# Gate pieces, reciprocals and normalising rearranged in the windowed attention of a two-layer trunk

### Which function is being tuned?

```python
def softmax_with_sink(s, sink):
    mx = jnp.maximum(jnp.max(s, axis=-1, keepdims=True), sk)
    e = jnp.exp(s - mx)
    return e / (jnp.sum(e, axis=-1, keepdims=True) + jnp.exp(sk - mx))

def latent_layer(x, mod, ctx, lp, alpha):
    parts, gate = modulate_project(x, mod, w_in)
    qa, ka, va, za, qm, km, vm, om, gm, zm, qw, kw, vw, zw, g_merge = parts
    ...
    yw = merge_heads(attend_band(qw, kw, vw, ck_w, cv_w, sink))
    ...
    return merge_residual(x, (ya, ym, yw), (za, zm, zw), g_merge, gate, ...)

def merge_residual(x, ys, zs, g_merge, gate, w_branch, w_out, ln_g, ln_b, alpha):
    gates = jnp.split(jax.nn.sigmoid(g_merge), N_BRANCH, axis=-1)
    merged = sum(gb * ((yb * jax.nn.silu(zb)) @ w_branch[i])
                 for i, (yb, zb, gb) in enumerate(zip(ys, zs, gates)))
    h = alpha * x + gate * (merged @ w_out)
    return (layer_norm(h) * ln_g + ln_b).astype(x.dtype)
```

### Which lines change?

Branch C's first two gate pieces are loaded ahead of all modulation pieces, and Pool splits both after the first four sink columns. The modulation steps of layer 0 become 1, 3 to 14, 16 to 18, 20 to 22 and 24 to 28; layer 1's stay. One reciprocal in branch C covers two units, and VectorE scales a unit's probabilities two steps behind its maximum, no longer one. Pool makes the remainders of the first two of the four gated outputs, which VectorE made before.

```diff
-MOD_AT = ((*range(2, 8), *range(10, 28)), (2, 4, 6, 8, 10, 12, 14, 16))
-COLUMNS_SPLIT = ((6, 11), (9, 18))
+MOD_AT = ((1, *range(3, 15), 16, 17, 18, 20, 21, 22, 24, 25, 26, 27, 28), (2, 4, 6, 8, 10, 12, 14, 16))
...
-                for n, (ll, c) in enumerate(LATE_CHUNKS[l]):
-                    if n == 1:
-                        add((br, "G", 0), "in", KD, (COL_G + BRANCH[br] * D, HALF), part=(0,))
+                add((br, "G", 0), "in", KD, (COL_G + BRANCH[br] * D, HALF), part=(0, 1))
+                for ll, c in LATE_CHUNKS[l]:
                     add(("gmod", ll, c), "mod", KD, (c * HALF, HALF), of=ll)
-                    if n == 1:
-                        add((br, "G", 0), "in", KD, (COL_G + BRANCH[br] * D, HALF), part=(1,))
...
+            def y_lo(l, j):
+
+                pool.wait_ge(y_hi[l], T + j + 1)
+                pool.tensor_tensor(yT[:, 1, j, 0:HALF], ytmp[:, :], yT[:, 0, j, 0:HALF].bitcast(F32), ALU.subtract)\
+                    .then_inc(y_ready[l], 1)
+
             def branch_c(l):
 
-                g = pieces.at[l, ("C", "G", 0)]
-                a, b = COLUMNS_SPLIT[l]
                 edge_rows(l)
-                sink_columns(l, range(a))
-                split(g[0], (a, a + 1))
-                sink_columns(l, range(a + 2, b))
-                split(g[1], (b, b + 1))
-                sink_columns(l, range(b + 2, NL))
+                sink_columns(l, range(4))
+                for p in pieces.at[l, ("C", "G", 0)][0:2]:
+                    split(p)
+                sink_columns(l, range(4, 20))
+                y_lo(l, 0)
+                sink_columns(l, range(20, 28))
+                y_lo(l, 1)
+                sink_columns(l, range(28, NL))
...
                         if br == "C":
-                            dve.wait_ge(exp_done, l * NL + s + 1)
+                            if s % 2 == 0:
+                                dve.wait_ge(exp_done, l * NL + s + 2)
+                                step(dve.reciprocal(rden[:, s % 4:s % 4 + 2], lsum[:, s % 4:s % 4 + 2]))
                         else:
                             wait_done(dve, (br, "S", s))
-                        step(dve.reciprocal(rden[:, o], lsum[:, o]))
+                            step(dve.reciprocal(rden[:, o], lsum[:, o]))
...
-                        if 1 <= s < NL + 1:
-                            normalise(s - 1)
+                        lag = 1 if br == "A" else 2
+                        if 0 <= s - lag < NL:
+                            normalise(s - lag)
...
                         if 2 < v <= NL + 2 and (v - 2) % (2 * LT) == 0:
-                            y_lo((v - 2) // (2 * LT) - 1)
+                            j = (v - 2) // (2 * LT) - 1
+                            if br == "A" or j >= 2:
+                                y_lo(j)
```

More of the change, by code:

```diff
@@ L873, in sink_columns, with split @@
                     pool.tensor_copy(probs("C", s)[:, n:n + 1], sink[:, 1, h:h + 1]).then_inc(sink_column[l], 1)
-            def split(p, between=()):
+            def split(p):
                 nonlocal copies
@@ L884, in split @@
                     pool.tensor_copy(hi, raw[:, p % 3, :, 0:width]).then_inc(raw_hi, 1)
-                    sink_columns(here[0], between[0:1])
                     pool.wait_ge(raw_hi, copies)
                 for j in range(2):
-                    if j:
-                        sink_columns(here[0], between[1:2])
                     ins = pool.tensor_tensor(lo[:, j, :], raw[:, p % 3, j, 0:width], hi[:, j, :].bitcast(F32), ALU.subtract)
                 ins.then_inc(raw_used, 1)
+            def y_lo(l, j):
+                pool.wait_ge(y_hi[l], T + j + 1)
+                pool.tensor_tensor(yT[:, 1, j, 0:HALF], ytmp[:, :], yT[:, 0, j, 0:HALF].bitcast(F32), ALU.subtract)\
+                    .then_inc(y_ready[l], 1)
             def branch_c(l):
-                g = pieces.at[l, ("C", "G", 0)]
-                a, b = COLUMNS_SPLIT[l]
                 edge_rows(l)
-                sink_columns(l, range(a))
-                split(g[0], (a, a + 1))
-                sink_columns(l, range(a + 2, b))
-                split(g[1], (b, b + 1))
-                sink_columns(l, range(b + 2, NL))
+                sink_columns(l, range(4))
[6 more added lines that the diff above has]
+                sink_columns(l, range(28, NL))
             def splits(l, first, last):
```

### Where does the old version spend its time?

How to read it: one execution, slowest core, us unless ns; L and a number is a source line. 1 busy time by engine, 2 the same in 40 slices (tenths; PEclk the granted TensorE clock), 3 DMA queues, 4 the chain that set the end, 5 groups by cost and what they waited for, 6 DMA issues and landing times.

```text
span 1550.4 us, 22424 instructions
## 1 busy us (share of the span) xinstructions
PE 1513.6 (98%) x8995; PEld 1247.3 (80%) x8995; DVE 733.6 (47%) x1403; ACT 464.3 (30%) x1035; POOL 642.9 (41%) x573
## 2 busy tenths in 40 slices
PE   8999999999999999999999999999999999999997
PEld 6798788886788887788878977889768888778886
DVE  5596710646423333722497584126571136262257
ACT  1246710145410123411144485012661003232010
POOL 3551045711245453145773400556114554423562
PEclk9999999999999999999999999999999999999999
DMA  9420022327222222025431100222311221211421
GB/s 338 116 72 29 1 62 75 100 68 243 74 70 78 68 68 62 28 76 183 121 128 41 52 21 15 68 82 82 103 39 55 82 82 55 69 48 50 168 82 68
DMA packets 80486, 128.69 MB, mean 83 GB/s; under 512 B 16444, under 2 KB 29184, under 8 KB 80384
## 3 DMA queue, kind: packets, MB, share of 16 engines
q1 hardware_dynamic: 78144, 122.03, 24.8%
q10 hardware_dynamic: 2240, 5.24, 0.9%
HBM read 120.96 MB, written 6.30 MB: 82 GB/s over the span
## 4 chain that ended last, share of the span: by engine, by line
PE 82%; DVE 8%; POOL 3%; issue 2%; ACT 2%; DMA 2%; SPq 1%; POOLq 0%; DVEq 0%; ACTq 0%
PE pb L1067 55%; PE pb L1212 5%; PE pb L1336 4%; PE pb L1092 3%; PE pb L1287 3%; PE pb L1255 2%; PE pb L1011 1%; PE pb L1262 1%; PE pb L1517 1%; DMA raw<-in_w_in 1%; PE pb L1380 1%; DVE ks L2183 1%; POOL slot_T L890 1%; POOL wsp L890 1%; DMA stage<-in_w_mod 1%
## 5 line engine op out<-in xcount | busy, mean ns | idle before, releaser
L1067 PE MATMUL pb<-wsp,act_T 128*128 128x512 f32 x3048 | 713.3, 391 | 4.0 <-DVE act_T L2122 2.1
L1067 PEld LDWEIGHTS pb<-wsp,act_T 128*128 128x128 f32 x3048 | 568.1, 188 | 128.4 <-issue 7.1
L884 POOL CAST wsp<-raw 128x1024 fp32r<-128x1024 f32 x128 | 136.6, 1067 | 657.0 <-PE pb L1067 588.8
L890 POOL TENSOR_TENSOR wsp<-raw,wsp 128x512 fp32r<-128x512 f32 x268 | 360.3, 1365 | 9.9
L1067 PE MATMUL pb<-wsp,yT 128*128 128x512 f32 x720 | 165.7, 389 | 0.0
L1067 PEld LDWEIGHTS pb<-wsp,yT 128*128 128x128 f32 x720 | 135.0, 188 | 27.9
L2646 DVE SCALAR_TENSOR_TENSOR mt<-tg,pb 128x512 f32<-128x512 f32 x40 | 27.4, 685 | 216.6 <-PE pb L1067 215.8
L1948 ACT ACTIVATE tg<-pb 128x512 f32<-128x512 f32 x60 | 35.9, 599 | 275.9 <-PE pb L1067 275.9
L1287 PE MATMUL pb<-ident,pr 128*128 128x128 f32 x480 | 73.3, 273 | 2.7 <-ACT pT L1829 2.4
L2345 DVE TENSOR_SCALAR pr<-pr,rden 128x640 f32<-128x640 f32 (+2 forms) x128 | 70.4, 550 | 4.5
L2646 DVE SCALAR_TENSOR_TENSOR merged<-tg,pb 128x512 f32<-128x512 f32 x20 | 13.7, 687 | 119.9 <-PE pb L1067 119.9
(11 more groups left out here) (303 smaller groups left out, 1987.7 us busy)
## 6 DMA issues: line engine op xcount, KB each, us to landing
raw<-in_w_in SPq DMA_DIRECT2D x112, 512.0 KB, 3.5
raw<-in_w_mod SPq DMA_DIRECT2D x32, 512.0 KB, 4.5
raw<-in_w_branch SPq DMA_DIRECT2D x24, 512.0 KB, 3.6
raw<-in_w_out SPq DMA_DIRECT2D x16, 512.0 KB, 3.7
stage<-in_w_mod SPq DMA_DIRECT2D x28, 256.0 KB, 7.4
raw<-in_w_in SPq DMA_DIRECT2D x16, 256.0 KB, 5.1
xh<-in_x_sample SPq DMA_DIRECT2D x6, 512.0 KB, 6.0
out<-xh ACTq DMA_DIRECT2D x5, 512.0 KB, 2.9
```

What stands on the lines that cost most here:

```text
L884: pool.tensor_copy(hi, raw[:, p % 3, :, 0:width]).then_inc(raw_hi, 1)
L890: ins = pool.tensor_tensor(lo[:, j, :], raw[:, p % 3, j, 0:width], hi[:, j, :].bitcast(F32), ALU.subtract)
L1067: mm = pe.matmul(dst, lhs(a, k, t), w[:, wa, j, 0:width], start=(k == 0 and n == 0), stop=(i == count - 1 and j == 1 and n == 2))
```

### How long did it take before?

| | us |
|---|---|
| median of 3 runs | 1553.38 |
| lowest and highest | 1553.29, 1554.37 |
| the profiled execution's own time | 1553.07 |
| its span in the profile | 1550.4 |
| TensorE busy | 1513.6 (98%) |
| VectorE busy | 733.6 (47%) |
| ScalarE busy | 464.3 (30%) |
| Pool busy | 642.9 (41%) |

### Did it help?

The kernel needs nearly the same time, 0.39% more.

The kernel became slower: 1560.05 us (median of six runs, 1558.04 to 1561.14) against 1553.60 us for the kernel before, run beside it. The ratio is 1.0039, with a 95% interval of 1.0028 to 1.0049. The profiled execution took 1561.14 us, with a span of 1559.2 us.

What follows compares the result with a forecast made beforehand. The prediction took TensorE to bound the kernel: 1553.4 - 2 (stream) - 1.5 (VectorE's relief) + 1.2 (later normalisation) = 1551.1 us. It predicted 1551.0 us, range 1547.3 to 1555.2.

Steps and rivals of the forecast that it cites:

- the size of that stall: Branch C, mostly layer 1: TensorE stalls 0.1 us in some 12 odd steps without values or modulation, about 1.2 us.
- the loop: Branch C: VectorE's maximum and scaling, 1.17 us after the scores of s+2, precede transposes of s; TensorE has 1.09 us.
- The other side: Branch C: stall of 0.4 us in 24 steps, nothing back from the stream, 1557 us; chance of slower 0.10.
- The cover: Layer 0's branch C: odd steps mostly have a modulation piece to cover the stall; no separate size given.
- The stream: Layer 0's branch C: gate pieces first return half of TensorE's 4.4 us waits for modulation pieces, about 2 us.
- the reason that the prediction gave: Layer 0's branch C: gate pieces' weight slots free late, so first modulation pieces behind land late; only half comes back.
- The relief of VectorE: Branch C, each layer: 16 reciprocals and two remainders less, about 3.9 us; 1.5 us counts, from layer 1's wait.

### Why was the prediction wrong?

**The main cause: the scaling behind the maximum of two units on.** With a lag of two, VectorE's queue holds the maximum of unit s+2 ahead of the scaling of unit s, while TensorE's transposes of s come one step after the scores of s+2. So in each step the scores, the maximum, the scaling and the transposes must follow one another, and only one step's work of TensorE covers them. Before, the scaling stood behind the maximum of s+1, with a whole step more. With the lag of one and the single reciprocals put back, and all else of the change kept, the kernel took 1551.12 us in place of 1560.05; the lag and the pairs (one reciprocal for two units) put into the kernel before gave 1561.63 us. The change with a lag of two and single reciprocals took 1561.91 us. It differs from the kernel of 1551.12 us in the lag alone, so it is the lag that costs.

**The step that failed: the size of that stall.** The prediction saw the loop, set 1.17 us of VectorE against 1.09 us of TensorE in an odd step (one without values or modulation), and wrote 0.1 us in some 12 steps, 1.2 us in all. Measured, TensorE waited 9.5 us in 20 places, 6.4 us of it in 14 places of layer 1, or 0.46 us each in the mean. The stalls were 20 and not 12, and each was over four times as long. Two errors made it small, shown by one turn of the loop in the changed kernel. The larger: TensorE's 1.09 us was a sum of durations (0.49 for transposes, 0.60 for scores), but the scores started at 1138.09 us when the transposes from 1137.85 had 0.25 us still to run by their record, so the two took 0.79 us from the end of one score to the end of the next. The trace before had the same overlap: transposes started at 1137.97 us, ahead of the recorded end of the scores at 1138.13. The smaller: VectorE's chain with its handoffs, from the end of the scores to the start of the transposes, was 1.25 us and not 1.17. The difference of 1.25 and 0.79 is the wait measured in that turn, 0.46 us. The Trainium skill says this of matmuls in TensorE: Matmul & The Clock Gate, section "Step-by-step: what each phase is for": the drain of one matmul overlaps the fill of the next, so back-to-back ones are spaced more closely than each takes. The trace agrees: the scores start 0.24 us after transposes recorded as 0.49 us long.

**The other side was named, and held too unlikely.** The prediction's strongest way to the other side was a stall of 0.4 us in 24 steps, with nothing back from the stream, and it gave a slower kernel one chance in ten. That stall is 9.6 us, and 9.5 us of waits were measured. Its 1557 us does not follow from its own terms: 1553.4 + 9.6 is 1563.0 us, and 1561.5 us with the 1.5 us that VectorE's relief was to bring. The range ended at 1555.2 us and left out even 1557. That the stall's size came so near was in part luck: it gave gate outputs and row copies in VectorE's queue as the reason, and in the turn above neither stands between the maximum and the scaling.

**The cover was right where a piece stood.** The prediction said that a modulation piece in an odd step hides the stall, so layer 0 would suffer less. Layer 0, with a piece in most steps, had 5 such waits, 2.9 us; layer 1 had 14. With layer 1's pieces moved to the odd steps no wait was left between 1114 and 1132 us, where there had been five. But the waits at the start of the branch grew, so the sum fell only from 6.4 to 5.6 us and branch C's time in layer 1, up to the gate projection, from 61.7 to 60.8 us; the total, 1558.45 us, is not clearly below 1560.05.

**The stream came out at the size forecast, but its waits explain only part.** The new order of gate and modulation pieces was to bring 2 us, half of TensorE's 4.4 us of waits for modulation pieces. The gate pieces first and the steps spread, alone, brought 2.2 us (1551.25 us; ratio 0.9989, interval 0.9979 to 0.9998), and these waits fell from 4.4 to 3.1 us. So 1.3 us is traced; the other 0.9 us is within the noise and not traced. What is left of the waits has the reason that the prediction gave: the first gate piece is split only when its weight slot comes free, so the piece behind it starts to load at 336.8 us and is used at 342.6 in the changed kernel.

**The relief of VectorE was not seen.** Fewer reciprocals and two remainders less were to bring 1.5 us. With Pool making the two remainders and everything else as in the kernel with the gate pieces first, the time was 1551.12 against 1551.25 us: no difference that these runs can tell. The pairs were had only with a lag of two. There they may have helped: 1560.05 us with them and 1561.91 without, but the intervals overlap. Placed ahead of the next maximum, with the pairs, the scaling waited 15.3 us for exponentials in layer 1, and the kernel took 1558.47 us. So the pairs save an operation of 0.16 us in every second step and buy it with the lag, which cost TensorE 0.46 us in about every second step of layer 1.

### What carries over to other kernels?

When an operation is moved back in an engine's queue, count the loop, not the busy time: from what it now waits behind to what waits for it, and how much work of the other engine lies in between in the shortest step, by starts and ends in the timeline and not by sums of durations. An engine that is 46% busy, as VectorE here, can set the pace in such a loop. A step that has spare work (here a modulation piece of 0.57 us) hides the loop, so the uncovered steps are the ones to cost.

### What did the runs show of the hardware that was not expected?

**The granted clock fell after the wait for the first piece.** The busy time of the changed kernel in 2 us stretches (PE, PEld, DVE, ACT, POOL with counts, then granted clock, DMA share and GB/s):

```profile
340.00:342.00 2.00, 0.55 (x3) 0.31 (x3) 1.60 (x4) 1.12 (x5) 0.76 (x2) 1.00 0.32 43
342.00:344.00 2.00, 1.45 (x17) 1.04 (x18) 0.00 (x0) 0.41 (x2) 0.00 (x0) 0.51 0.93 351
344.00:346.00 2.00, 2.00 (x16) 1.34 (x18) 1.15 (x4) 0.39 (x1) 0.19 (x1) 0.50 0.87 274
346.00:348.00 2.00, 2.00 (x18) 1.34 (x9) 0.49 (x2) 0.90 (x3) 0.00 (x0) 0.50 0.48 159
```

TensorE was busy for 0.55 of 2 us, and then ran at 0.50, which is 1.2 GHz, to 348 us; a modulation step took 1.01 us in the chain of waits at 345.6 and 0.57 at 352.4. In the run with layer 1's pieces on odd steps, whose layer 0 is the same program, the clock stayed at 1.00 and layer 0's stage took 71.1 us in place of 73.7. So some 2.6 us of a single execution comes and goes with this (an estimate from these two stages), and the profiled one has it. That fits the spread of 3 us between the six runs: the three with a mean granted clock of 0.999 took 1558.04 to 1559.21 us, the three at 0.996 to 0.998 took 1560.89 to 1561.14. It is no part of the main cause. The change with single reciprocals, 1561.77 us in its profiled execution, had full clock there; the one with the lag of one and single reciprocals put back fell to 0.54 there and took 1551.07. The fall at this place came in three of the six profiled kernels with the gate pieces first and in neither of the two without; whether it belongs to that order is not shown. The Trainium skill's page TensorE: Matmul & The Clock Gate, section "What's actually happening", names the two levels 1.2 and 2.4 GHz and says that the clock is throttled after idling. The trace agrees: 0.50 and 1.00, and the fall came behind two waits of 1.18 and 1.41 us.

**A scaling beside Pool's subtraction took three times as long**, 1.32 us in place of 0.42 with layer 1's pieces on odd steps, while Pool's took 1.27 us. The mean scaling of 128x384 in layer 1's branch C was 0.533 us before, with the two splits of gate pieces running beside it, and 0.434 after. The end of the scaling went by the end of Pool's operation, and not by its own start: it came 0.21 us after Pool's at 1135.61 us, and 0.21 us after it too in two scalings of this shape in the kernel before, which started 0.64 and 0.46 us after Pool's operation and took 0.84 and 1.03 us. The Trainium skill's SBUF — State Buffer, section "SBUF: two separate sides", says that VectorE and GpSimd share a pair of ports, which for some operations of VectorE one holds for a whole instruction while the other stands. The trace agrees that the later one ends behind the earlier; but 0.21 us is half of the 0.42 that a scaling takes alone, so it is not shown that the whole of it stood.
